# Gated linear recurrence of the mixer: output normalisation, query copies and the third key product in other places

## The diff under test

Normalising the output of t - 1 stands behind the states of t in VectorE's order; the turn of t stands one step later in TensorE's order, the last one behind the last chunk. The query copies `QEH`/`QEL` run on ScalarE, with a semaphore of their own. The product for `KK` stands behind the first operands. The filler ahead of the first score goes from 14 to 6 matmuls, and the filler behind the first two turns is gone.

```diff
@@ -413,6 +413,8 @@
         gla_act = sem("gla_act")
         mix_out = sem("mix_out")
         gla_ops = sem("gla_operands")
+        gla_keys = sem("gla_keys")
+        gla_parts = sem("gla_parts")
         gla_scored = sem("gla_scored")
         gla_cut = sem("gla_cut")
         gla_kv = sem("gla_kv")
@@ -1088,14 +1090,16 @@
 
 
                 if t == 0:
-                    occupy(6, 14)
+                    occupy(6, 6)
                 pe.wait_ge(gla_ops, t + 1)
-                if t >= 2:
-                    pe.wait_ge(out_cut, t - 1)
+                if t >= 3:
+                    pe.wait_ge(out_cut, t - 2)
                 for h in range(GLA_H):
                     rows, p = slice(DK * (h % 2), DK * (h % 2 + 1)), h // 2
                     mm3(PS[:, 4 + h % 2, P * p:P * (p + 1)], KIH[rows, p, :], KIL[rows, p, :],
                         QIH[rows, p, :], QIL[rows, p, :], True, True)
+                if t == 0:
+                    pe.wait_ge(gla_keys, 1)
                 for p in range(2):
                     x = pe.transpose(PS[:, 5, P * (p + 2):P * (p + 3)], KK[:, p, t * P:(t + 1) * P], IDENT[:, :])
                 x.then_inc(gla_scored, 1)
@@ -1116,6 +1120,7 @@
             def output(t):
 
                 pe.wait_ge(gla_states, t + 1)
+                pe.wait_ge(gla_parts, t + 1)
                 for p in range(2):
                     w = slice(2 * DV * p, 2 * DV * (p + 1))
                     for e in range(2):
@@ -1131,23 +1136,19 @@
 
                 pe.wait_ge(out_gated, t + 1)
                 if t < T - 1:
-                    pe.wait_ge(gla_cut, t + 2)
+                    pe.wait_ge(gla_cut, min(t + 3, T))
+                if t:
+                    pe.wait_ge(out_cut, t)
                 for f in range(GLA_H):
                     x = pe.transpose(PS[:, 5, f * P:(f + 1) * P], OT[:, t, f * P:(f + 1) * P], IDENT[:, :])
                 x.then_inc(out_turned, 1)
 
-            s, v, o = score, key_values, output
-
-            def f(t):
-
-                turn_output(t)
-                if t < 2:
-                    occupy(4, 11)
+            s, v, o, f = score, key_values, output, turn_output
 
             features(c + 12, 0, freed=0, steps=[[], [(s, 0)], [(v, 0)], [(o, 0), (s, 1)]])
-            features(c + 16, 0, freed=4, steps=[[(v, 1)], [(f, 0), (o, 1), (s, 2)], [(v, 2)],
-                                                [(f, 1), (o, 2), (s, 3)]])
-            features(c + 20, 0, freed=8, steps=[[(v, 3)], [(f, 2), (o, 3)], [(f, 3)], []])
+            features(c + 16, 0, freed=4, steps=[[(v, 1)], [(o, 1), (s, 2)], [(f, 0), (v, 2)],
+                                                [(o, 2), (s, 3)]])
+            features(c + 20, 0, freed=8, steps=[[(f, 1), (v, 3)], [(o, 3)], [(f, 2)], [(f, 3)]])
             pe.wait_ge(out_cut, 4)
             c = FIRST["out2"]
             for k in range(4):
@@ -1596,7 +1597,7 @@
             ve.tensor_tensor(by_chunk(KK[:, :, :]), ends.to_broadcast([P, 2, NCH, GCH]),
                              by_chunk(BT[:, :, :]), SUB).then_inc(gla_prep, 1)
 
-            for n, (o, src) in enumerate(((QI, QG), (KI, KG), (KK, KG))):
+            for n, (o, src) in enumerate(((QI, QG), (KI, KG))):
                 ve.wait_ge(gla_act, n + 2)
                 x = ve.tensor_tensor(o[:, :, :], o[:, :, :], src, M)
             own(x)
@@ -1622,12 +1623,9 @@
                 ve.tensor_tensor(KTL[:, :], PS[:, 5, 2 * P:4 * P], KTH[:, :].bitcast(F32), SUB)
                 own.settled()
                 ve.tensor_tensor(SML[:, :], SMF[:, :], SMH[:, :].bitcast(F32), SUB).then_inc(gla_cut, 1)
-                ve.wait_ge(gla_ops, t + 1)
-                for e in range(2):
-                    k = slice(GCH * e, GCH * (e + 1))
-                    ve.tensor_copy(QEH[:, e, :, k], QIH[:, :, k].bitcast(F32))
-                    x = ve.tensor_copy(QEL[:, e, :, k], QIL[:, :, k].bitcast(F32))
-                own(x)
+                if t < T - 1:
+
+                    ve.wait_ge(gla_parts, t + 1)
 
             def states(t):
 
@@ -1675,15 +1673,18 @@
                                  OH[:, :, w].bitcast(F32), SUB).then_inc(out_cut, 1)
 
             operands(0)
+            ve.wait_ge(gla_act, 4)
+            ve.tensor_tensor(KK[:, :, :], KK[:, :, :], KG, M).then_inc(gla_keys, 1)
             for t in range(T):
                 cut_scores(t)
                 if t < T - 1:
                     operands(t + 1)
+                if t >= 2:
+                    output_lo(t - 2)
+                states(t)
                 if t:
                     norm_output(t - 1)
-                states(t)
-                if t:
-                    output_lo(t - 1)
+            output_lo(T - 2)
             ve.wait_ge(mix_out, 12)
             own(ve.tensor_tensor(U[:, :, 2:S + 2], U[:, :, 2:S + 2], CV[:, :, :], M))
 
@@ -1944,6 +1945,16 @@
                 for m in range(4):
                     act.copy(o[:, m, :], PS[:, m, :]).then_inc(mix_out, 1)
 
+            def query_parts(t):
+                act.wait_ge(gla_ops, t + 1)
+                if t:
+                    act.wait_ge(gla_out, t)
+                for e in range(2):
+                    k = slice(GCH * e, GCH * (e + 1))
+                    act.copy(QEH[:, e, :, k], QIH[:, :, k].bitcast(F32))
+                    x = act.copy(QEL[:, e, :, k], QIL[:, :, k].bitcast(F32))
+                x.then_inc(gla_parts, 1)
+
             def output_out(t):
                 act.wait_ge(gla_out, t + 1)
                 act.copy(OT[:, t, :], PS[:, 6, :]).then_inc(out_copied, 1)
@@ -1958,13 +1969,24 @@
                          PS[:, 5, :].rearrange("p (f n) -> p f n", f=4)).then_inc(gla_hi, 1)
 
             c = FIRST["gla"]
+            query_parts(0)
             copy_banks(CV, c + 16)
-            for t in range(T):
-                output_out(t)
-                output_std(t)
-                output_hi(t)
-                if t == 1:
-                    copy_banks(U[:, :, 2:S + 2], c + 20)
+            output_out(0)
+            query_parts(1)
+            output_std(0)
+            output_out(1)
+            query_parts(2)
+            output_hi(0)
+            copy_banks(U[:, :, 2:S + 2], c + 20)
+            output_std(1)
+            output_out(2)
+            query_parts(3)
+            output_hi(1)
+            output_std(2)
+            output_out(3)
+            output_hi(2)
+            output_std(3)
+            output_hi(3)
             copy_banks(QK, c + 24)
             for f in range(T):
                 act.wait_ge(conv_done, f + 1)
```

## The program it belongs to

```python
q_i = q * jnp.exp(b)
k_i = k * jnp.exp(-b)
k_s = k * jnp.exp(b_last - b)
...
scores = jnp.einsum('nbhck,nbhsk->nbhcs', q_i, k_i)
scores = jnp.where(causal, scores, 0.0)
o_intra = jnp.einsum('nbhcs,nbhsv->nbhcv', scores, v)
chunk_kv = jnp.einsum('nbhsk,nbhsv->nbhkv', k_s, v)
...
def step(state, inp):
    dec, kv_c = inp
    return dec[..., None] * state + kv_c, state
...
o_inter = jnp.einsum('nbhck,nbhkv->nbhcv', q_i, state_prev)
o = o_intra + o_inter
...
o = rmsnorm(o, gla_norm_g[l])
o = o * jax.nn.silu(p_g)
u = c_c * c_h
o_conv = c_b * causal_depthwise_conv(u, conv_w[l])
mixed = jnp.concatenate([o_gla, o_conv], axis=-1) @ w_out[l]
```

## Where the time went without the edit

| | |
|---|---|
| time, median of 3 runs | 2030.5 us (2030.24 to 2031.71) |
| the profiled execution | 2030.17 us, span 2028.4 us |
| PE busy | 1973.6 us (97%) |
| DVE busy | 871.5 us (43%) |
| POOL busy | 1275.3 us (63%) |
| chain that ended last | PE 85%, DVE 9%, POOL 3%, ACT 1% |
| PE's second chunk of the first group ends, filler starts | 1505.88 us |
| first score matmul, t = 0 | 1510.15 us |
| first key_values matmul, t = 0 | 1516.81 us |
| last turn, t = 3, on the chain of waits | 1599.41 us |
| PE chunk between two steps (1511.17 to 1516.81) | 5.64 us |
| score(1): first matmul to the end (1527.01 to 1528.27) | 1.26 us |
| key_values(0): first matmul to next chunk (1516.81 to 1518.06) | 1.25 us |
| DVE, t = 2: cut of the scores (1549.24) to the query copies (1551.57) | 2.33 us |
| the four query copies (1551.57 to 1552.23) | 0.66 us |
| next operands (1552.23 to 1553.43) | 1.20 us |
| normalising t = 1 (1553.43 to 1559.97) | 6.54 us |
| normalising t = 3 (1593.05 to 1597.09) | 4.04 us |
| states, to the second STL's end (1559.97 to 1565.94) | 5.97 us |

### Its profile

One profiled execution on the slowest core, in us unless ns is written; L12 is line 12 of the kernel. 1 busy time (PEld: TensorE's weight loads), 2 busy tenths in 40 slices (PEclk: granted clock), 3 DMA queues, 4 the chain that ended last, 5 costly groups with the idle time before them and its releaser, 6 DMA issues.

```text
span 2028.4 us, 24690 instructions
## 1 busy us (share of the span) xinstructions
PE 1973.6 (97%) x9261; PEld 1636.5 (81%) x9261; DVE 871.5 (43%) x1217; ACT 314.4 (15%) x599; POOL 1275.3 (63%) x831
## 2 busy tenths in 40 slices
PE   9989999999999999999999999999999999999998
PEld 8778878888887878888788888877887778888886
DVE  3368182243339510472732443386368840000234
ACT  1248120000003100362300000033111130000001
POOL 5488576667775557775566677755453456666675
PEclk9999999999999999999999999999999899999999
DMA  6410333333332323212233333322222123333332
GB/s 212 124 42 1 94 98 99 94 100 97 93 116 71 94 84 95 68 56 74 73 117 100 93 94 103 93 88 89 75 74 63 58 88 93 99 98 93 95 102 73
DMA packets 53410, 181.32 MB, mean 89 GB/s; under 512 B 6552, under 2 KB 9290, under 8 KB 53210
## 3 DMA queue, kind: packets, MB, share of 16 engines
q1 hardware_dynamic: 46512, 165.17, 26.3%
q10 hardware_dynamic: 6826, 15.11, 2.3%
HBM read 176.56 MB, written 3.70 MB: 89 GB/s over the span
## 4 chain that ended last, share of the span: by engine, by line
PE 85%; DVE 9%; POOL 3%; ACT 1%; issue 1%; DMA 0%; POOLq 0%; DVEq 0%
PE PS L588 83%; PE PS L747 1%; DVE X L1382 1%; POOL WL L488 1%; DVE STL L1637 1%; POOL AQL L494 1%; POOL AKL L494 1%; DVE X L1483 0%; DVE OT L1666 0%; PE PS L815 0%; DVE X L1365 0%; POOL PB L517 0%; POOL WH L485 0%; DVE PTL L1309 0%; ACT PTH L1800 0%
## 5 line engine op out<-in xcount | busy, mean ns | idle before, releaser
L488 POOL TENSOR_TENSOR WL<-RW,WH 128x1024 fp32r<-128x1024 f32 x303 | 767.8, 2534 | 25.3
L485 POOL TENSOR_SCALAR WH<-RW 128x1024 fp32r<-128x1024 f32 x303 | 354.2, 1169 | 673.8 <-PE PS L588 650.8
L588 PE MATMUL PS<-XTH,WH 128*128 128x512 f32 x1168 | 457.6, 392 | 2.9 <-DVE XTL L1415 1.9
L588 PE MATMUL PS<-XTL,WH 128*128 128x512 f32 x1168 | 455.4, 390 | 0.0
L588 PE MATMUL PS<-XTH,WL 128*128 128x512 f32 x1168 | 455.1, 390 | 0.0
L588 PE MATMUL PS<-WL,HSH 128*128 128x512 f32 x688 | 267.6, 390 | 2.1 <-POOL WL L488 2.1
L588 PE MATMUL PS<-WH,HSL 128*128 128x512 f32 x688 | 267.7, 389 | 0.0
L588 PE MATMUL PS<-WH,HSH 128*128 128x512 f32 x688 | 267.6, 389 | 0.0
L588 PEld LDWEIGHTS PS<-XTH,WH 128*128 128x128 f32 x1168 | 219.7, 188 | 51.2 <-DVE XTL L1415 3.9
L588 PEld LDWEIGHTS PS<-XTH,WL 128*128 128x128 f32 x1168 | 219.7, 188 | 46.0
L588 PEld LDWEIGHTS PS<-XTL,WH 128*128 128x128 f32 x1168 | 219.7, 188 | 44.3
(11 more groups left out here) (313 smaller groups left out, 2339.5 us busy)
## 6 DMA issues: line engine op xcount, KB each, us to landing
RW<-stream SPq DMA_DIRECT2D x303, 512.0 KB, 3.6
BC<-gate_rows SPq DMA_DIRECT2D x16, 256.0 KB, 3.3
G<-gain_rows ACTq DMA_DIRECT2D x5, 512.0 KB, 3.9
XS<-xt ACTq DMA_DIRECT2D x4, 512.0 KB, 8.2
X<-x ACTq DMA_DIRECT2D x1, 2048.0 KB, 10.7
G<-bias_vecs ACTq DMA_DIRECT2D x4, 512.0 KB, 5.7
out<-X SPq DMA_DIRECT2D x4, 512.0 KB, 2.6
bias_rows<-QM ACTq DMA_DIRECT2D x1, 1536.0 KB, 6.9
```

The costliest lines, as they stand in the source:

```text
L485: pool.tensor_scalar(WH[:, j % WS, :], RW[:, j % RAW, :], 1.0, 1.0, ALU.mult, ALU.mult).then_inc(hi_split, 1)
L488: pool.tensor_tensor(WL[:, j % WS, :], RW[:, j % RAW, :], WH[:, j % WS, :].bitcast(F32), ALU.subtract).then_inc(lo_split, 1)
L588: return pe.matmul(o, a, b, start=start, stop=stop)
```

## A guess before measuring

The prediction took VectorE to set the pace, its loop in series and TensorE padded by filler. It summed -14 (fourth output) + 4 (tail) + 3 (clock) to about -7 us: 2023.5 us, range 2018 to 2029.5.

## Timing with the edit

Change in run time: -0.17%.

| | before | after |
|---|---|---|
| median of 13 runs each | 2030.59 us (2029.83 to 2033.23) | 2027.26 us (2024.73 to 2029.87) |
| ratio | | 0.9983, 95% interval 0.9975 to 0.9990 |
| the profiled execution, its span | 2030.17 us, 2028.4 us | 2028.25 us, 2026.4 us |
| PE, DVE, POOL busy | 1973.6, 871.5, 1275.3 us | 1968.2, 855.9, 1275.1 us |

The changed kernel is 3.3 us faster, 0.17%: a gain clear of zero, but under half of the forecast 7 us, and inside the 0.2% to which the prediction gave a chance of 0.23. The profiled executions differ by only 2.0 us, because the stage as a whole began 1.53 us later in the one of after: VectorE's copy into BT, ahead of everything that was changed, starts at 1495.09 us before and at 1496.62 us after.

What follows compares the result with a forecast made beforehand.

Steps and rivals of the forecast that it cites:

- An earlier start, 2.6 us: Stage's start: KK product (about 2 us) off the first score's way, eight fillers of 0.24 us gone; first output near 1521.5.
- Slots (from one output's start to the next) of 16.3, then 17 to 18.5 us: Recurrence: 16.3 us in place of 20.95, then 17 to 18.5 by VectorE's work; fourth output near 1573, 14 us earlier.
- the 16.8 us given for TensorE: Slots 2 and 3: TensorE alone, without filler, needs about 16.8 us.
- The copies on ScalarE: Slots: query copies moved to ScalarE; the prediction gives them no size of their own.
- The tail: 22.5 us from the fourth output to the projection, a loss of 4: Fourth output to projection: cut, products, normalising and last cut in series take about 22.5 us, where it took 18.4.
- the products of U and CV (4 us): Tail, on VectorE: convolution products between the third output's cut and the last normalising, priced at 4 us.
- its way to a slower kernel: Slots 2 and 3: GpSimd's cuts stretch VectorE's work, slots stay near 21 us, end near 2035 us; slower had chance 0.09.
- No chunk behind the last turn: Tail: no chunk now follows the last turn, which waits for cut, products and normalising in series; no size of its own.
- About 3 us for the clock, more than falls away: Projection's start: after TensorE idles about 8 us its clock falls as before (0.77 and 0.72), costing about 3 us net.
- The sum: Whole kernel: -14 to the fourth output, +4 tail, +3 clock, about -7 us.

## Review

### Why the prediction was right about the way and had twice the size

The main cause of the measured outcome: normalising each output behind the states shortened the recurrence as forecast, by 14.7 us up to the fourth output, but the last output's normalising stayed behind the convolution's first products (into the tiles U and CV) on VectorE, and there TensorE stood 11 us and then ran at the lower clock. The tail, from the fourth output to the projection, gave back 8.3 us and the clock 2.9, so 3.5 us were left in the profiles and 3.3 in the medians. With the last output normalised and cut ahead of the convolution, and nothing else moved, the projection started 9.5 us earlier and the kernel took 2023.53 us in place of 2027.26; the rest went into a wait of 4.80 us for the convolution in the middle of the projection and a low clock behind it.

- *An earlier start, 2.6 us.* Right: 2.8 us. The KK product behind the operands and eight filler matmuls less give it: with both undone, and the copies back on VectorE, the first output comes as late as before; the two were not measured one by one.
- *Slots (from one output's start to the next) of 16.3, then 17 to 18.5 us.* Right in size: 16.84, 17.05 and 17.08. The working was looser than that: the terms named for the first slot add up to 16.5, and those named for VectorE in the others to 14.9 to 17.4, not 17 to 18.5. What was met is the 16.8 us given for TensorE: on the chain of waits the third slot is TensorE's alone (17.04 of 17.08 us), and of the second 10.1 us are. With the order changed and the copies, the KK product and the first filler as in the kernel before they are 16.8, 17.2 and 17.1, and that kernel took 2028.85 us. With the normalising put back ahead of the states they were 20.9, 30.3 and 26.1 us and the kernel took 2054.42 us, where TensorE's clock also fell to 0.50 and VectorE waited for ScalarE. No run put back the filler behind the first two turns alone.
- *The copies on ScalarE.* The prediction counted them within the slots and gave them no term of their own. Put back on VectorE, together with the KK product and the first filler as in the kernel before, they cost 0.13 us over three slots: they are hardly on the path, which in the changed kernel's slots runs mostly through TensorE (it waits 0.5 us in all for the states).
- *The tail: 22.5 us from the fourth output to the projection, a loss of 4.* This is the term that was mis-sized. It took 26.5 us, a loss of 8.3. The chain was the right one (third output's cut, U, CV, normalising, one tap, the last cut), and normalising at 4.0 us and the tap at 2.7 us were right; "the products of U and CV (4 us)" was wrong. That figure was read where GpSimd had stood idle. In the changed kernel the chunks that TensorE finished there set off two of its cuts, one on each product, and these took 4.16 and 4.53 us, 4.7 us more together. With those cuts held back the U product took 2.28 us again and the normalising began 4.7 us earlier; the tap that the cuts then met took 6.38 us in place of 2.73, and only 1.1 us came off the time. The prediction had named such a stretch as its way to a slower kernel, but for the slots and not for the tail. TensorE, which was to idle about 8 us there, stood 11.0. The third output's turn behind a chunk has a part in the tail too: VectorE stood idle 3.22 us for it; no run took that out.
- *No chunk behind the last turn.* The prediction named it with the tail's loss. It made no difference that could be told: with the last turn ahead of the last chunk TensorE stood 11.3 us at one place in place of 8.7 and 2.3 at two, and the ratio was 0.9983 both times.
- *About 3 us for the clock, more than falls away.* The size of the loss was right, 2.9 us, but not as a net figure, since more fell away: in the kernel before, the fourth output and the chunk behind it ran partly at the low clock and took 12.47 us, and in the changed one 8.47. These 4.0 us are already in the tail's 26.5, so the sum holds. The projection's first matmuls started 0.43 us apart in place of 0.23 and its stretch took 36.45 us in place of 33.55. With filler for TensorE in the wait the clock stayed at 1.00, the stretch took 33.68 us and the kernel 2025.14 us, 2.1 us less.
- *The sum.* 14 - 4 - 3 forecast, 14.7 - 8.3 - 2.9 found.

### What to carry to other kernels

When a loop is shortened, follow its last turn to the end: what stood behind it on the same engine, here the convolution, becomes the new path, and it keeps most of what the loop gave. Price that work with its neighbours as they will then be, not as the trace of before has them; a product timed beside an idle engine can cost twice as much beside a busy one. And an engine that is made to wait can lose more than the wait, as TensorE's clock did here; filler that looks like waste may be holding it up, and is best taken out after the waits are gone.

### What the runs showed of the hardware that had not been expected

An instruction of VectorE's with two inputs in SBUF is held up by about as much as a cut of GpSimd still has to run. The U product started at 1583.95 us, when a cut had 2.01 us left, and took 1.88 us longer than alone (4.16 against 2.28); with the last output normalised first it started with 1.38 us of a cut left and took 1.26 us longer (3.54). The four first products of CV, with one such input and a column of scalars, lay over both instructions of a cut (1.18 and 2.39 us) and took 2.85 us longer. With GpSimd quiet both were at their old length. The Trainium skill, "SBUF — State Buffer", section "SBUF: two separate sides", says that VectorE and GpSimd share one pair of ports under an exclusive lock, so that a VectorE instruction with two SBUF inputs and a GpSimd one that reads SBUF do not run side by side: the one that comes second waits for the whole instruction of the other. The trace agrees, with 1.88 us added where 2.01 us of the cut were left.

Not all of VectorE's work is held up. The statistics of the normalising, with one input, took 0.87 and 0.38 us under a cut (1557.98 to 1560.36 us in the changed kernel) and the same 0.87 and 0.38 us at 1592.71 us without one. The instruction behind them, with two inputs, took 0.93 us in place of 0.16 and ended at 1560.39 us, with the cut.

It works in a ring: GpSimd starts a cut when TensorE is done with a chunk, so the less TensorE stands, the more cuts fall on VectorE's work. With TensorE no longer standing in the tail, VectorE's convolution took 27.6 us against 19.1, and TensorE then waited 4.80 us for it.
